# Weight blocks of the seven-product scheme: requested earlier, spaced five ring groups apart, prepared in other portions

### What does this kernel compute?

```
def conv_ffn(x, w_gate, w_up, conv_w, conv_b, w_down):
    ...
    return (jax.nn.silu(gc) * u) @ w_down

for l in range(DEPTH):
    y = mixer_sublayer(x, w_in[l], lbs[l], a_norm_w[l], c_sinks[l], w_out[l], cos, sin)
    x = layer_norm(ALPHA * x + y, ln1_g[l], ln1_b[l])
    y = conv_ffn(x, w_gate[l], w_up[l], conv_w[l], conv_b[l], w_down[l])
    x = layer_norm(ALPHA * x + y, ln2_g[l], ln2_b[l])
```

### What was edited?

`SETS_AT` places the sets of both halves five groups apart, where the first half had distances of 5, 4, 4 and 4 (five sets and four sets a layer as before). The two transfers of a set's weights wait for the second and the fourth product of the set in front, not for all seven; the order of two products is exchanged for that, and every product counts in `set_used`. DVE's four sums of a set move from ring step `at` to `at + 1` (two) and `at + 2` (two), its seven low parts from `at + 1` to `at + 3` in portions of 2, 3 and 2 to `at + 2` and `at + 3` in portions of 2 and 5; `at` is still six behind the ring group of the set in front. ACT's high parts move one step later. The additions of the products' banks are spread over three steps in place of two.

```diff
-SETS_AT = ((11, 16, 20, 24, 28), (36, 41, 46, 51))
+SETS_AT = ((9, 14, 19, 24, 29), (38, 43, 48, 53))
...
+SET_STEP = [max(a + 6, 8) for a in SET_LOAD]
+PRODUCTS = ("A12", "S4", "A11", "S3", "S1", "S2", "A22")
+FACTORS = ("B21", "B22", "B11", "T3", "T1", "T2", "T4")
+PER_SET = len(FACTORS)
+SUM_ORDER = ("T1", "T3", "T2", "T4")
+LAST_READ = (4, 2)
 SLOT = {"B11": 0, "B12": 1, "T3": 1, "B21": 2, "B22": 3, "T1": 4, "T2": 5, "T4": 6}
-TARGET = (0, 2, 4, 5, 7, 6, 1)
+TARGET = (0, 2, 4, 7, 5, 6, 1)
...
-                        if layer + k > 0:
-                            sp.wait_ge(set_used, set_count(layer, k - 1))
                         for kk in (1, 0):
+                            if layer + k > 0:
+                                sp.wait_ge(set_used, PER_SET * (set_count(layer, k) - 2) + LAST_READ[kk])
                             row = (GK * pair + kk) * P
                             sp.dma_start(sraw[:, 2 * kk:2 * kk + 2, :].rearrange("p s n -> p (s n)"),
                                          w_down[layer, row:row + P, half * 2 * CW:(half + 1) * 2 * CW])\
-                                .then_inc(set_in, 16)
+                                .then_inc(set_in[kk], 16)
...
             def set_high(layer, k, part):
 
-                names = (FACTORS[0:2], FACTORS[2:5], FACTORS[5:7])[part]
-                for name in names:
-                    if name[0] == "T":
-                        act.wait_ge(set_sums, 4 * (set_count(layer, k) - 1) + ("T1", "T3", "T2", "T4").index(name) + 1)
-                    elif name == "B21":
-                        act.wait_ge(set_in, 32 * set_count(layer, k))
+                for i in ((0, 1), (2, 3, 4), (5, 6))[part]:
+                    name = FACTORS[i]
+                    if i == 0:
+                        act.wait_ge(set_in[1], 16 * set_count(layer, k))
+                    if i == 2:
+                        act.wait_ge(set_in[0], 16 * set_count(layer, k))
+                    if name in SUM_ORDER:
+                        act.wait_ge(set_sums, 4 * (set_count(layer, k) - 1) + SUM_ORDER.index(name) + 1)
             def set_steps(layer, n):
 
-                for k, a in enumerate(SET_LOAD):
-                    if k < PREPARED and n == max(a + 6, 8):
+                for k, at in enumerate(SET_STEP):
+                    if k < PREPARED and n == at + 1:
                         form_high(layer, k)
-                    part = n - max(a + 6, 8)
-                    if 0 <= part < 3:
-                        set_high(layer, k, part)
+                    if 0 < n - at < 4:
+                        set_high(layer, k, n - at - 1)
...
-            def products(layer, c):
+            def add_products(layer, c, t):
 
                 cols = slice(c * CW, (c + 1) * CW)
                 if c % 2 == 0:
-                    for t in range(TT):
-                        wait_read(dve, layer, in_banks(c)[t], ("down", c))
-                for i in range(4):
-                    for t in range(TT):
-                        banks = SUMS[t][c % 2]
-                        if i >= len(banks):
-                            continue
-                        if i == 0 and c % 2 == 1:
-                            ins = dve.scalar_tensor_tensor(xres[:, t, cols], xres[:, t, cols], ALPHA,
-                                                           ps[:, banks[i], :], ALU.mult, ALU.add)
-                        else:
-                            ins = dve.tensor_tensor(xres[:, t, cols], xres[:, t, cols], ps[:, banks[i], :], ALU.add)
-                        link(ins)
-                if c % 2 == 1:
-                    for b in (4, 5, 6, 7):
-                        dve.nop().then_inc(psum_free[b], 1)
-                else:
-                    for t in range(TT):
-                        last = dve.bn_stats(stats[:, t, c, :], xres[:, t, cols])
-                    link(last)
+                    wait_read(dve, layer, in_banks(c)[t], ("down", c))
+                for i, bank in enumerate(SUMS[t][c % 2]):
+                    if i == 0 and c % 2 == 1:
+                        link(dve.scalar_tensor_tensor(xres[:, t, cols], xres[:, t, cols], ALPHA, ps[:, bank, :],
+                                                      ALU.mult, ALU.add))
+                    else:
+                        link(dve.tensor_tensor(xres[:, t, cols], xres[:, t, cols], ps[:, bank, :], ALU.add))
+
+            def free_products():
+
+                for b in (4, 5, 6, 7):
+                    dve.nop().then_inc(psum_free[b], 1)
+
+            def chunk_stats(c):
+
+                cols = slice(c * CW, (c + 1) * CW)
+                for t in range(TT):
+                    last = dve.bn_stats(stats[:, t, c, :], xres[:, t, cols])
+                link(last)
...
-            def set_sum(layer, k):
+            def set_sum(layer, k, part):
 
                 done = 4 * (set_count(layer, k) - 1)
-                dve.wait_ge(set_in, 32 * set_count(layer, k))
                 slot = lambda name: sraw[:, SLOT[name], :]
-                dve.tensor_tensor(slot("T1"), slot("B12"), slot("B11"), ALU.subtract).then_inc(set_sums, 1)
-                dve.wait_ge(set_sums, done + 1)
-                dve.tensor_tensor(slot("T3"), slot("B22"), slot("B12"), ALU.subtract).then_inc(set_sums, 1)
-                dve.tensor_tensor(slot("T2"), slot("B22"), slot("T1"), ALU.subtract).then_inc(set_sums, 1)
-                dve.wait_ge(set_sums, done + 3)
-                dve.tensor_tensor(slot("T4"), slot("B21"), slot("T2"), ALU.subtract).then_inc(set_sums, 1)
+                if part == 0:
+                    for kk in range(GK):
+                        dve.wait_ge(set_in[kk], 16 * set_count(layer, k))
+                    if layer + k > 0:
+                        dve.wait_ge(set_used, PER_SET * (set_count(layer, k) - 1))
+                    dve.tensor_tensor(slot("T1"), slot("B12"), slot("B11"), ALU.subtract).then_inc(set_sums, 1)
+                    dve.wait_ge(set_sums, done + 1)
+                    dve.tensor_tensor(slot("T3"), slot("B22"), slot("B12"), ALU.subtract).then_inc(set_sums, 1)
+                else:
+                    dve.tensor_tensor(slot("T2"), slot("B22"), slot("T1"), ALU.subtract).then_inc(set_sums, 1)
+                    dve.wait_ge(set_sums, done + 3)
+                    dve.tensor_tensor(slot("T4"), slot("B21"), slot("T2"), ALU.subtract).then_inc(set_sums, 1)
 
             def set_low(layer, k, part):
 
-                for i in ((0, 1), (2, 3, 4), (5, 6))[part]:
+                for i in ((0, 1), (2, 3, 4, 5, 6))[part]:
                     name = FACTORS[i]
                     if i == 0:
                         dve.wait_ge(set_sums, 4 * set_count(layer, k))
-                    dve.wait_ge(set_hi, 7 * (set_count(layer, k) - 1) + i + 1)
+                    dve.wait_ge(set_hi, PER_SET * (set_count(layer, k) - 1) + i + 1)
                     dve.tensor_tensor(slo[:, SLOT[name], :], sraw[:, SLOT[name], :],
                                       shi[:, SLOT[name], :].bitcast(F32), ALU.subtract).then_inc(set_lo, 1)
 
             def set_steps(layer, n):
 
-                for k, a in enumerate(SET_LOAD):
-                    at = max(a + 6, 8)
-                    if k < PREPARED and n == at - 1:
+                for half in range(2):
+                    summed, c = SET_STEP[(PREPARED, len(SETS))[half] - 1] + 3, 2 * half
+                    if n == summed + 1:
+                        for t in range(TT):
+                            add_products(layer, c, t)
+                    if n == summed + 2:
+                        chunk_stats(c)
+                        add_products(layer, c + 1, 0)
+                    if n == summed + 3:
+                        add_products(layer, c + 1, 1)
+                        free_products()
+                if n == DOWN_ENDS[1] + LAG:
+                    y_chunk(layer, 1, 1, in_banks(1))
+                for k, at in enumerate(SET_STEP):
+                    if k < PREPARED and n == at:
                         form_sums(layer, k)
+                    if n == at + 1:
+                        set_sum(layer, k, 0)
                     if k < PREPARED and n == at + 1:
                         form_low(layer, k)
-                    if n == at:
-                        set_sum(layer, k)
-                    if 0 < n - at < 4:
-                        set_low(layer, k, n - at - 1)
+                    if n == at + 2:
+                        set_sum(layer, k, 1)
+                        set_low(layer, k, 0)
+                    if n == at + 3:
+                        set_low(layer, k, 1)
                 for half in range(2):
-                    summed = SETS_AT[half][-2] + 9
-                    if n == summed:
+                    if n == SET_STEP[(PREPARED, len(SETS))[half] - 1] + 3:
                         y_chunk(layer, 1, 2 * half, in_banks(2 * half))
-                    if n == summed + 1:
-                        products(layer, 2 * half)
```

(24 more changed lines are left out.)

### Where does the old version spend its time?

One profiled execution on the slowest core, in us unless ns is written; L12 is line 12 of the kernel. 1 busy time (PEld: TensorE's weight loads), 2 busy tenths in 40 slices (PEclk: granted clock), 3 DMA queues, 4 the chain that ended last, 5 costly groups with the idle time before them and its releaser, 6 DMA issues.

```text
span 2231.0 us, 28589 instructions
## 1 busy us (share of the span) xinstructions
PE 2204.4 (99%) x11370; PEld 1882.7 (84%) x11370; DVE 1531.2 (69%) x2034; ACT 1073.2 (48%) x1405; POOL 242.6 (11%) x250
## 2 busy tenths in 40 slices
PE   9999999999999999999999999999999999999998
PEld 7888888888888888778888888888888888887787
DVE  6655676786667666787685566767866666677876
ACT  5444555444444445444354445554444444455443
POOL 1751000220000000000008410002200000000000
PEclk9999999999999999999999999999999999999999
DMA  8655565666666666656665554755666666666565
GB/s 276 194 169 161 152 217 176 184 190 191 189 191 190 191 189 210 195 170 198 209 193 169 162 165 146 226 177 182 189 189 189 190 190 190 191 216 194 162 199 186
DMA packets 210213, 420.94 MB, mean 189 GB/s; under 512 B 13056, under 2 KB 15136, under 8 KB 209056
## 3 DMA queue, kind: packets, MB, share of 16 engines
q1 hardware_dynamic: 207216, 406.37, 58.8%
q0 software_dynamic: 2432, 12.22, 1.6%
q10 hardware_dynamic: 432, 0.52, 0.1%
HBM read 416.97 MB, written 2.10 MB: 188 GB/s over the span
## 4 chain that ended last, share of the span: by engine, by line
PE 92%; DVE 5%; DMA 2%; issue 0%; SPq 0%; ACT 0%; POOLq 0%; POOL 0%; DVEq 0%
PE ps L1489 29%; PE ps L1493 15%; PE ps L1375 13%; PE ps L1377 13%; PE ps L1376 13%; DMA sraw<-in_w_down_dram 2%; DVE slo L1054 1%; DVE wlo L914 1%; PE ps L1539 1%; PE ps L1541 1%; PE ps L1540 1%; PE ps L1420 1%; PE ps L1638 1%; PE ps L1612 1%; DVE xres L1000 1%; PE ps L1589 1%
## 5 line engine op out<-in xcount | busy, mean ns | idle before, releaser
L914 DVE TENSOR_TENSOR wlo<-raw,whi 128x1024 fp32r<-128x1024 f32 x731 | 927.0, 1276 | 521.7 <-ACT whi L647 516.0
L647 ACT ACTIVATE whi<-raw 128x1024 fp32r<-128x1024 f32 x731 | 769.4, 1059 | 738.8 <-DMA raw<-in_w_up_dram 216.9
L1489 PE MATMUL ps<-xT,whi 128*128 128x512 f32 x2816 | 657.3, 390 | 0.0
L1489 PEld LDWEIGHTS ps<-xT,whi 128*128 128x128 f32 x2816 | 522.4, 188 | 104.5 <-ACT qkT L668 0.4
L1375 PE MATMUL ps<-whi,xT 128*128 128x512 f32 x920 | 369.0, 401 | 0.0
L1377 PE MATMUL ps<-whi,xT 128*128 128x512 f32 x920 | 359.1, 390 | 0.0
L1376 PE MATMUL ps<-wlo,xT 128*128 128x512 f32 x920 | 358.2, 389 | 0.0
L1493 PEld LDWEIGHTS ps<-xT,wlo 128*128 128x128 f32 x2816 | 350.5, 192 | 7.5
L1493 PE MATMUL ps<-xT,wlo 128*128 128x256 f32 x2816 | 352.8, 283 | 0.0
L1375 PE MATMUL ps<-whi,hT 128*128 128x512 f32 x552 | 216.3, 392 | 4.7 <-DVE wlo L914 4.7
L1376 PE MATMUL ps<-wlo,hT 128*128 128x512 f32 x552 | 216.1, 391 | 0.0
(11 more groups left out here) (237 smaller groups left out, 1587.3 us busy)
## 6 DMA issues: line engine op xcount, KB each, us to landing
raw<-in_w_gate_dram SPq DMA_DIRECT2D x176, 512.0 KB, 4.0
raw<-in_w_up_dram SPq DMA_DIRECT2D x176, 512.0 KB, 4.0
raw<-in_w_in_dram SPq DMA_DIRECT2D x175, 512.0 KB, 3.7
raw<-in_w_down_dram SPq DMA_DIRECT2D x140, 512.0 KB, 4.2
raw<-in_w_out_dram SPq DMA_DIRECT2D x64, 512.0 KB, 4.2
sraw<-in_w_down_dram SPq DMA_DIRECT2D x36, 512.0 KB, 4.8
xres<-in_x_dram POOLq DMA_DIRECT2D x4, 512.0 KB, 5.9
lnb<-in_ln_g_dram POOLq DMA_DIRECT2D x2, 1024.0 KB, 8.1
```

The lines of the kernel that those rows point to most:

```text
L647: act.activation(whi[:, s, :, :], raw[:, s, :, :], ACT.Copy).then_inc(hi_done, 1)
L914: dve.tensor_tensor(wlo[:, s, :, :], raw[:, s, :, :], whi[:, s, :, :].bitcast(F32), ALU.subtract)\
L1489: return pe.matmul(ps[:, bank, :], whi[:, s, kk, m * P:(m + 1) * P], xT[:, kt, :, :].rearrange("p a s -> p (a s)"), start=kt == 0, stop=kt ...
```

### What were the times without the change?

| what | before |
|---|---|
| median time (range of 3 runs) | 2232.48 us (2232.12 to 2232.66) |
| the profiled execution's own time | 2233.07 us |
| its span in the profile | 2231.0 us |
| PE busy | 2204.4 us (99%) |
| DVE busy | 1531.2 us (69%) |
| ACT busy | 1073.2 us (48%) |
| PE waits for `slo` (low parts of a set), both layers | 7.6 us in 13 waits, longest 0.6 |
| PE waits for `wlo` (low parts of a ring group) at L1375, both layers | 4.7 us in 2 waits, longest 2.4 |
| low parts of h's sums for one set (`form_low`, L1030 and L1032), DVE | 0.55 us and 0.28 us, overlapping by 0.08 |

### What happened to the run time?

The edit hardly moved the run time (+0.32%).

The changed kernel takes 2239.65 us (median of 7 runs, 2238.74 to 2241.42); the kernel before took 2232.65 us beside it. The ratio is 1.0032, 95% interval 1.002 to 1.0043: about 7 us slower. The profiled execution after took 2238.74 us, with a span of 2236.7 us.

The account below looks back on a forecast made before the run. PE was taken to set the end throughout the down projection. Losses of 28 us from late sums and low parts plus 2 us of crowding, minus 16 us gained, made 14 us more: 2246 us, between 2234 and 2257.

Parts of the forecast that it names:

- Main cause: Down projection: sums and low parts tied to later ring groups cost PE 2.3 us a first-half set, 1.6 a second-half one.
- four-group distances: Down projection: PE loses time only at sets four groups apart, about 16 us over two layers; five apart, nothing.
- The sum: Whole kernel: 28 + 2 - 16, so 14 us more.
- The loss of the kernel before: PE in the down projections: 6.4 us idle and about 1.7 us of clock in one window, about 16 us over two layers.
- The loss after: PE in the down projections: 28 us from late sums and low parts, plus 2 us from crowded additions.
- The step that failed: DVE's ring groups: subtraction from 1027.18 to 1028.40 for a request at 1021.76, ending 6.6 us after it.
- the end of a wait for weights: Down projection: with the earlier request a set's weights land well before DVE wants them; with the spacing, removes about 16 us.
- the crowding at the first half's end: Additions at the first half's end: crowding keeps perhaps 1 us a layer.
- The strongest way to the other side: Ring loads land earlier, DVE has no backlog, sets lose 0.3 us or less: about 2221 us; faster by over 0.2%: 0.15.

### Why was the prediction right, and too high in size?

**Main cause.** The forecast was that the kernel gets slower because DVE's sums and low parts of a set now stand behind ring groups that are subtracted too late. That is the cause: with only DVE's and ACT's portions put back to their old steps the changed kernel took 2221.3 us in place of 2239.7, and PE's 14.2 us of waits for the sets' low parts were gone. With the four sums of a set alone put back by one and two steps it took 2220.8 us, so the sums' place carries it. A sum costs 0.69 us of DVE, and in the changed kernel DVE idles up to 6.69 us ahead of the ring group behind which the sums now stand.

**The gain was real.** It was said that four-group distances are what the kernel before lost by and that five apart it loses nothing. With the new spacing alone the kernel before took 2221.8 us in place of 2232.2. But not all of the loss was at the sets: at the first half's end, where the additions of the products crowd DVE, it lost 8.4 us in both layers together, and with the new spacing alone it still lost 6.9 there. So the change contains a gain of about 10.5 us and, in the moved portions, a loss of about 18 us; 7 us is what was measured.

**The sum was too high: +14 us forecast, +7 us measured.** Two terms were mis-sized, both of the loss of PE in the down projections; their difference is 5.0 us, of the 5.7 us by which the profiled executions differ. Both were found by adding up the distances between the starts of successive matmuls beyond 0.227 us, wherever one was over 0.30 us.

- The loss of the kernel before was put at 16 us, from idle time and mean clock; it was 20.1 us (10.1 and 10.0 a layer). Idle time by the profile leaves out some 0.16 us of each wait, in which the last matmul's modelled end still counts as busy, and about 0.1 us of restart behind it. The Trainium skill, page "Trainium Kernel Development and Optimization", section "Performance Expectations", warns that matmul busy time is a bad metric for how close a kernel is to roofline, since matmuls are pipelined; this case agrees as far as idle time goes: at one wait of the changed kernel 0.67 us were lost from start to start, and the profile shows 0.51 us idle.
- The loss after was put at 30 us; it was 25.1 us (13.4 and 11.7). A set of the first half was to lose 2.3 us and lost 1.7 on average, one of the second half 1.6 and lost 1.2. The step that failed is the time from a ring group's request to its subtraction. It was put at 6.6 us to the subtraction's end, 5.4 us to its start, read from one load of the kernel before that landed 4.3 us after its request. In the changed kernel the loads behind which the sums stand were subtracted 4.8 us after their request on average: the ring's loads land there after 3.7 us (median), where the kernel before had 4.2, whether or not a load follows the one in front of it closely. The change itself does this, by its early request: with the sets' weights requested late in the changed kernel the median was 4.0 us, the subtraction came 5.4 us after the request, and the kernel took 2246.2 us in place of 2239.7. So the early request, which the forecast took only for the end of a wait for weights, pays here by sooner ring loads. By what way a set's transfers delay even loads that are requested well behind them is not shown. Against that, the crowding at the first half's end cost 1.9 us a layer, not 1.

**The strongest way to the other side** was said to be ring loads that land early, so that a set loses 0.3 us or less and the kernel takes 2221 us. The loads did land earlier than forecast, but only by some 0.6 us, and a set still lost 1.2 to 1.7 us on average; 2221 us came only with the sums back in DVE's idle gap.

Not settled: whether the early request or the spread additions are worth anything with the old steps. The two kernels that differ by them (all the old steps in the changed kernel, and the spacing alone in the kernel before) took 2221.3 and 2221.8 us, which is no difference, though the ring's loads landed after 3.8 us in the one and 4.1 us in the other.

### What carries over to other kernels?

When work is put behind step n of a ring on an in-order engine, its earliest time is that step's load, copy and subtraction, not its own data's arrival: count from the request of the ring group in front of it, and take that load's time from a kernel that requests as the new one will. Look for the engine's idle gaps first, and put new work into them; here 2.7 us of sums a set fitted into a gap of up to 6.7 us, and outside it the kernel was some 18 us slower. And a change that couples a good part with a bad one shows only their difference: run each alone before keeping or dropping both.

### What did the runs show of the hardware?

PE's clock can fall after one short wait. In the kernel with the old steps, PE waited 2.44 us for `wlo` in layer 0, and the second window below, which begins 0.9 us after the wait's end, shows a granted clock of 0.57:

```profile
core 0: us, PE busy (x) PEld busy (x) DVE busy (x) ACT busy (x) POOL busy (x), PEclk, DMA share, GB/s
996.00:1000.00 4.00, 1.55 (x7) 0.96 (x7) 3.97 (x6) 1.06 (x1) 0.00 (x0) 1.00 0.47 150
1000.00:1004.00 4.00, 4.00 (x12) 3.13 (x11) 4.00 (x5) 1.06 (x1) 0.00 (x0) 0.57 0.00 0
```

Eight matmuls or so followed each other at 0.43 us, the lower of the two levels (1.2 in place of 2.4 GHz), which cost about 1.6 us. The same wait of 2.44 us in layer 1 of the same run had no such matmuls behind it. In the kernel before, both layers' waits of 2.43 and 2.26 us had them; the waits of 1.66 us in the changed kernel and of 2.02 us with the spacing alone had not. Nor does the length of the wait alone decide it: in the kernel with the late request the clock fell to 0.64 behind a wait of 1.77 us, and stayed at 1.00 behind one of 2.11 us:

```profile
940.00:944.00 4.00, 4.00 (x20) 3.30 (x19) 4.00 (x6) 0.00 (x0) 0.00 (x0) 1.00 0.09 9
...
2146.00:2150.00 4.00, 3.67 (x10) 2.46 (x11) 4.00 (x7) 2.02 (x2) 0.00 (x0) 0.64 0.31 114
```

So a wait of about 2 us can cost almost double, and not every time.
